# Feed-forward: the fourth weight sum and the Silu multiply of the first pair change places on VectorE

**Profile.** How to read it: one execution, slowest core, us unless ns; L and a number is a source line. 1 busy time by engine, 2 the same in 40 slices (tenths; PEclk the granted TensorE clock), 3 DMA queues, 4 the chain that set the end, 5 groups by cost and what they waited for, 6 DMA issues and landing times.

```text
span 2640.1 us, 38061 instructions
## 1 busy us (share of the span) xinstructions
PE 2612.2 (99%) x15755; PEld 2292.5 (87%) x15755; DVE 2036.8 (77%) x2041; ACT 1545.3 (59%) x1703; POOL 211.8 (8%) x178
## 2 busy tenths in 40 slices
PE   9999999999999999999999999999999999999998
PEld 7889999978878899998788789999788789999787
DVE  8887854698798686547998995676997995676887
ACT  6656674465555567644556555555656555655654
POOL 1000170010010003400101000000100100000100
PEclk9999999999999999999999999999999999999999
DMA  6746545466465554545647466444755646543662
GB/s 214 241 157 200 160 148 176 136 214 222 160 228 172 169 168 156 176 135 184 231 160 231 160 206 177 151 144 152 239 192 191 200 160 193 158 137 129 220 233 104
DMA packets 388778, 474.18 MB, mean 180 GB/s; under 512 B 28855, under 2 KB 348671, under 8 KB 388352
## 3 DMA queue, kind: packets, MB, share of 16 engines
q1 hardware_dynamic: 384190, 469.86, 54.9%
q10 hardware_dynamic: 4418, 1.90, 0.3%
HBM read 466.09 MB, written 5.64 MB: 179 GB/s over the span
## 4 chain that ended last, share of the span: by engine, by line
PE 85%; DVE 10%; ACT 2%; issue 1%; DVEq 1%; DMA 0%; ACTq 0%
PE bank L421 25%; PE bank L423 25%; PE bank L422 25%; DVE w_lo L1216 3%; PE bank L992 1%; DVE w_lo L408 1%; PE bank L572 1%; DVE conv_acc L2169 1%; ACT w_hi L1112 1%; DVE sum_t_t L1266 1%; PE bank L1832 1%; PE bank L1808 1%; DVE sum_t L1257 1%; ACT w_hi L402 0%; DVE block L1260 0%
## 5 line engine op out<-in xcount | busy, mean ns | idle before, releaser
L421 PE MATMUL bank<-w_hi,xn_hi 128*128 128x512 f32 (+2 forms) x1568 | 582.4, 371 | 1.7 <-DVE xn_lo L552 1.4
L423 PE MATMUL bank<-w_hi,xn_lo 128*128 128x512 f32 (+2 forms) x1568 | 573.2, 366 | 0.0
L422 PE MATMUL bank<-w_lo,xn_hi 128*128 128x512 f32 (+2 forms) x1568 | 572.4, 365 | 0.0
L408 DVE TENSOR_TENSOR w_lo<-raw,w_hi 128x2048 fp32r<-128x2048 f32 (+2 forms) x190 | 412.2, 2171 | 197.4 <-ACT w_hi L402 196.9
L1216 DVE TENSOR_TENSOR w_lo<-raw,w_hi 128x2048 fp32r<-128x2048 f32 x192 | 448.5, 2336 | 8.9 <-ACT w_hi L1112 8.6
L1112 ACT ACTIVATE w_hi<-raw 128x2048 fp32r<-128x2048 f32 x192 | 367.1, 1912 | 137.8 <-DMA raw<-in_ffn_w_down 39.8
L402 ACT ACTIVATE w_hi<-raw 128x2048 fp32r<-128x2048 f32 (+3 forms) x199 | 359.7, 1808 | 76.6 <-PE bank L423 74.1
L421 PE MATMUL bank<-xn_hi,w_hi 128*128 128x256 f32 (+1 forms) x1376 | 397.0, 288 | 1.0 <-DVE w_lo L408 1.0
L422 PE MATMUL bank<-xn_lo,w_hi 128*128 128x256 f32 (+1 forms) x1376 | 389.0, 283 | 0.0
L423 PE MATMUL bank<-xn_hi,w_lo 128*128 128x256 f32 (+1 forms) x1376 | 389.0, 283 | 0.0
L421 PEld LDWEIGHTS bank<-w_hi,xn_hi 128*128 128x128 f32 x1568 | 296.2, 189 | 51.0 <-issue 2.4
(11 more groups left out here) (394 smaller groups left out, 4257.2 us busy)
## 6 DMA issues: line engine op xcount, KB each, us to landing
raw<-in_w_in SPq DMA_DIRECT2D x122, 1024.0 KB, 5.3
raw<-in_ffn_w_in SPq DMA_DIRECT2D x126, 512.0 KB, 5.3
raw<-in_ffn_w_out SPq DMA_DIRECT2D x44, 1024.0 KB, 5.2
raw<-in_ffn_w_down SPq DMA_DIRECT2D x44, 1024.0 KB, 5.1
raw<-in_ffn_w_gate SPq DMA_DIRECT2D x64, 512.0 KB, 4.6
raw<-in_ffn_w_up SPq DMA_DIRECT2D x64, 512.0 KB, 6.0
block<-in_ffn_w_in SPq DMA_DIRECT2D x48, 512.0 KB, 7.2
block<-in_ffn_w_gate SPq DMA_DIRECT2D x24, 512.0 KB, 6.6
```

Source lines behind the costliest of these rows:

```text
L408: dve.tensor_tensor(in_order(kind, slot, w_lo), as_loaded(kind, slot), in_order(kind, slot, w_hi).bitcast(F32), ALU.subtract).then_inc(s_l ...
L421: pe.matmul(out, a_hi, b_hi, start=start, stop=False, skip_group_check=check)
L422: pe.matmul(out, a_hi, b_lo, start=False, stop=False, skip_group_check=check)
L423: return pe.matmul(out, a_lo, b_hi, start=False, stop=stop, skip_group_check=check)
```

**Starting point.**

| what | value |
|---|---|
| median of 3 runs | 2642.26 us (2641.55 to 2642.43) |
| profiled execution, its own time | 2642.32 us |
| span of the profiled execution | 2640.1 us |
| TensorE busy | 2612.2 us (99%) |
| VectorE busy | 2036.8 us (77%) |
| ScalarE busy | 1545.3 us (59%) |
| GpSimd busy | 211.8 us (8%) |
| mean granted TensorE clock | 0.999 |

**Task.**

```python
def swiglu(h, w_in, w_out):
    gate, up = jnp.split(h @ w_in, 2, axis=-1)
    return (jax.nn.silu(gate) * up) @ w_out

x = x + FFN_HALF * swiglu(rmsnorm(x, ffn1_norm[l]), ffn1_w_in[l], ffn1_w_out[l])
```

**Patch.** In `two` of `ffn_dve` the branch for the first pair is taken out, so that the first pair has the order of the other two: the fourth sum stands before the Silu multiply and the low half of b22. Nothing else changes; GpSimd's low halves of the x sums stay as they are.

```diff
             def two(u):
                 lo("t2", u)
-                if u == TWOS[0]:
-                    hide(u, 0, bank[4][:, 256:512], gate_act[:, 0, :])
-                    lo("b22", u)
-                    sum_t4(u)
-                else:
-                    sum_t4(u)
-                    hide(u, 0, bank[4][:, 256:512], gate_act[:, 0, :])
-                    lo("b22", u)
+                sum_t4(u)
+                hide(u, 0, bank[4][:, 256:512], gate_act[:, 0, :])
+                lo("b22", u)
                 lo("t3", u)
                 used("t2", u)
```

**Outcome.** Change in run time: +0.16%.

The changed kernel takes 2645.95 us (median of 20 runs, 2643.15 to 2650.0) against 2642.23 us for the kernel before (20 runs, 2641.49 to 2643.85). The ratio is 1.0016 with a 95% interval of 1.0009 to 1.0023: slower by 3.7 us, about 0.15%. The interval leaves out 1, so the slowing is real, though it is less than the 0.2% that the prediction set as what a measurement of this kernel can tell from no change. The forecast was +2.0 us, 2644.3 us, in a range of 2642.6 to 2647.0 us.

A forecast was written before the change was run, and what follows sets the result against it. TensorE bounds the kernel, busy 2612.2 us of a 2640.1 us span. Span 2640.1 + 2.0 (eight pairs at 0.25 us) + 2.2 around the span = 2644.3 us, range 2642.6 to 2647.0 us.

The forecast's parts named there:

- Parts (1) to (3): First pair: multiply and lo b22 start 2.20 us later, u2 stays; TensorE's wait moves to t2, t3 starts 0.57 us later.
- Part (4): Behind t2: groups t3, t4 and g0 take 2.73 us each, giving back 0.32 us, leaving +0.25 us a feed-forward.
- the late loads stay late: Rival: groups behind the longer wait keep their slow pace, 0.57 us a pair, +4.6 us, 2646.9 us; chance 0.10.
- Parts (5) to (7): ScalarE's earlier split gains and costs 0; other queues hold up no transfer; line 1347's sum fits by under 0.1 us.
- The sum: Over the eight first pairs: 8 x 0.25 = 2.0 us, or 8 x 0.57 = 4.6 us at the other end.
- the clock rival: At t2, TensorE's clock halves for twelve matmuls after a 2.2 us standstill: 24.8 us over eight pairs, 2667 us; chance 0.04.
- the prediction's own sign of being wrong: Clock under 1.00 in t2, line 1335 still holding up t3, or another VectorE instruction holding up TensorE later.

The follow-up runs named there:

- second and third execution: Changed kernel, unaltered, profiled again in two further runs: medians 2645.98 us and 2645.97 us; the second's profiled execution took 2645.58 us.
- the fifth run: Kernel before, order of the pair unaltered, with all four low halves of the x sums on VectorE instead of GpSimd: 2640.88 us, 0.9994 times.

**Why the prediction was right, and by how much it missed.**

**Parts (1) to (3), the wait moves.** Right. Eight waits of 2.08 us on average for line 1221 stand where eight of 1.46 us for line 1335 stood, and u2 keeps its place in the queue (9.20 and 9.19 us behind lo t2).

**Part (4), what comes back.** Right. The groups t3, t4 and g0 take 2.72 us each, no late weight load is left among them, and the pair costs 0.25 us in the second feed-forward, 0.15 to 0.26 us in the eight. The rival *the late loads stay late* falls with that.

**Parts (5) to (7), covers.** Right. ScalarE's earlier split brings nothing, SyncE issues its next load 9.30 us behind lo t2 both times (584.68 against 575.38; 585.37 against 576.07), and line 1347's sum (now 1342) starts 16.19 us behind lo t2 as before, so the margin of under 0.1 us held.

**The sum.** 8 x 0.25 = 2.0 us was forecast for the queues. The trace gives 1.75 us; with the standstill filled, whole or in part, 1.6 and 0.9 us are measured over the kernel before. The queue term was sized a little too high, by 0.25 us in all by the trace.

**The rivals, the mis-sized step.** The forecast lay 1.65 us under the median, and that is in the main the clock rival. I had treated it as all or nothing, eight pairs at 2.85 us for 24.8 us, and gave it 0.04. It came to pass in part: in the two traces of changed-kernel executions near the median at one of the eight places, for 1.6 us, some eight matmuls and not twelve. With that the prediction's own sign of being wrong came up, a clock under 1.00 in t2 (0.51 and 0.50 in the second and third execution); the execution profiled first does not show it. So the forecast is right for the queues, and of the 3.7 us measured about 1.6 us come from a cause to which it gave almost no chance.

The mechanism is the one that the rival named, a standstill longer than any in the kernel before behind which the clock falls to half. The rule of the Trainium skill (TensorE: Matmul & The Clock Gate, Part 1: The HAM clock gate), by which an idle TensorE falls back to half its clock and activity brings it back, agrees with the rows at 0.51 behind the standstill. What failed is the use made of the earlier trace rows: 1.5 us at full clock was held against a loss at 2.2 us, though the prediction itself said that no row shows a standstill of that length. That the median lies in the range is partly luck: the range's upper end had been set for the late weight loads, and seven of the 20 runs lie above it.

**What stays open.** Why one standstill of 2.1 us costs the clock and the other seven of the same length do not, why the stretch fell on the first feed-forward in both executions that showed one, and how many there are in the slowest bunch. The rest of the spread goes at least in part with the moment at which the clock comes up at the start: in the three traces of the changed kernel the matmuls ahead of the first pair stand up to 1.3 us apart by it.

**What to carry to other kernels.**

When an in-order queue is the late one and has no idle time, changing the order inside it moves a wait and does not remove it; where the queue itself stands still, as VectorE did for 1.30 us in the fifth run, another order can fill that time. Ask which of the waiting groups is left with the longest single standstill, and not only for the sum. A TensorE wait that grows past the longest one in the present trace is a new case for the clock: test it, or fill it with idle matmuls, before putting a price on it. And look at all the run times, since one profiled execution can be the one in which it did not happen.

**What the runs showed of the hardware that I had not expected.**

- **The clock can be lost behind a standstill of 2.1 us, and not each time.** At eight places of 2.0 to 2.1 us in one execution it fell at none in one trace and at one in two traces, behind eight of 4.3 us at all eight, and behind eight of 1.4 or 1.5 us at none. A stretch cost about 1.6 us: some eight matmuls at 0.43 us instead of 0.23 us.
- **GpSimd's subtraction and VectorE's lengthen each other.** A 128x2048 VectorE subtraction that began during GpSimd's three low halves took up to 3.38 us, and 2.29 us with GpSimd idle; a GpSimd low half took 3.2 us there, and one that began beside shorter VectorE instructions 1.30 us. GpSimd's 9.48 us became three VectorE instructions with a place of 0.60 us each.
